# A hybrid decoder step on eight cores: the start-up loads and products cut into quarters, and one attention step reordered

### What is the reference?

```python
mod = silu(c) @ w_ada + b_ada                       # 6 vectors: sh1, sc1, ga1, sh2, sc2, ga2
h = rms_norm(x, g_mix) * (1 + sc1) + sh1
q, k, v, q_g, k_g, v_g, r_g, a_low = split(h @ w_in)
o_sb = stick_breaking_attention(q, k_all, v_all)    # softplus of the scores, reversed cumulative sums, exp
o_g = gated_linear_attention(q_g, k_g, v_g, log_sigmoid(a_low @ w_gla_gate + b) / 16)
x = x + ga1 * (concat(o_sb, rms_norm(o_g) * silu(r_g)) @ w_out)
h2 = rms_norm(x, g_ffn) * (1 + sc2) + sh2
x = x + ga2 * (square(relu(h2 @ w_up)) @ w_down)
y = rms_norm(x, g_final)
```

### What does the change do?

The conditioning quarter is laid out in four pieces in memory, each load reads one contiguous piece, and c and the vectors come in one load. The first four tiles go one at a time: conditioning product, copy, turn, one VectorE operation for `mul1`, split; TensorE takes `hi*hi` as soon as the two hi parts are there, then `lo_v`, then `lo_h`. VectorE makes the first `v_hi`. The second half's `mul1` goes ahead of adding the squares; the last four splits of x move into the step that splits `v`, and the adding of squares goes behind it. In attention step five (`s == 4`) the order is written out. In the first feed-forward panel, sums of squares move from ahead of the panel and from `k == 4` to `k == 5` and `k == 7`.

```diff
-    steps = [("early_ada", 0), ("early_rows", 0), ("early_squares", 0), ("early_turn", 0), ("early_mul", 0),
-             ("lead", (0, 1)), ("firsts", (0, 0, 3)), ("early_ada", 1), ("early_rows", 1), ("early_squares", 1), ("firsts", (1, 0, 1)),
-             ("early_turn", 1), ("early_mul", 1), ("firsts", (1, 1, 3)), ("lead", (2, 3)), ("firsts", (2, 0, 3)), ("firsts", (3, 0, 3)), ("squares", (1, 0)),
-             ("x", (1, 0)), ("first", 3), ("ada", 3), ("squares", (0, 1)), ("adds", 0), ("rows", 1), ("first", 4),
-             ("second", 0), ("index", 0), ("turn", 1), ("mul1", 1), ("first", 5), ("x", (0, 1)), job("V", "B", 0), ("squares", (1, 1)), ("x", (1, 1)),
+    steps = [("early_squares", 0), ("early_ada", 0), ("early_rows", 0), ("early_turn", 0), ("lead", 0)]
+    for k in range(4):
+        steps.append(("v_hi", k))
+        if k < 3:
+            steps += [("early_ada", k + 1), ("early_rows", k + 1)]
+        if k == 1:
+            steps.append(("early_squares", 1))
+        steps.append(("v_lo", k))
+        if k < 3:
+            steps.append(("early_turn", k + 1))
+        steps.append(("h_lo", k))
+        if k < 3:
+            steps.append(("lead", k + 1))
+    steps += [("squares", (1, 0)),
+             ("x", (1, 0)), ("first", 3), ("ada", 3), ("rows", 1), ("squares", (0, 1)), ("first", 4),
+             ("turn", 1), ("mul1", 1), ("second", 0), ("first", 5), ("adds", 0), job("V", "B", 0), ("squares", (1, 1)), ("x", (1, 1)),
...
+        if s == 4:
+            steps += [("values", 1), ("job", PLACE["VT", "T", 0]), ("weigh", 2), ("turn_w", 2), ("scan", 3), ("score", 4), ("soften", 4),
+                      ("job", PLACE["VT", "T", 1]), ("sub", 3)]
+            continue
...
+            sp_.dma_start(cvec, c_in).then_inc(s_c, 16)
             load_early(0)
+            load_v(0)
             load_early(1)
+            load_early(2)
+            sp_.dma_start(xraw[0][:, 2:4, :], x_early_in[1]).then_inc(s_xe[1], 16)
+            load_v(1)
+            load_early(3)
...
                     if name == "U0":
                         pe.wait_ge(s_xm, k + 1)
                         pe.wait_ge(s_xn, 2 + k // 2)
-                        if k == 4:
+                        if k == 5:
+                            own_sums(2)
+                        if k == 7:
                             own_sums(3).then_inc(s_ns, 1)
...
+                elif step == "v_hi":
+
+                    pe.wait_ge(s_hh, i + 1)
+                    if i == 0:
+                        pe.wait_ge(s_vh0, 1)
+                    else:
+                        pe.wait_ge(s_vh, i)
+                    for t in range(3):
+                        pe.matmul(bank[job_bank(t)], tokens(t, i)[0], hi_v[:, i, :], start=(i == 0), stop=False, skip_group_check=True)
...
                 elif step == "second":
                     for k in range(4, KD):
                         v_high(k)
+                        h_high(0, k)
...
             dve.memset(eps, EPS).then_inc(s_cd, 1)
+            dve.memset(bank[0], 0.0).then_inc(s_cd, 1)
...
-            dve.memset(bank[0], 0.0).then_inc(s_cd, 1)
...
                 elif step == "second":
-                    for k in range(4, 7):
-                        v_low(k)
+                    for k in range(4, KD):
+                        if k < 7:
+                            v_low(k)
+                        h_low(0, k)
```

More of the change, by code:

```diff
@@ L57 @@
 ADA_AT = {i: n for n, i in enumerate(ADA_ORDER)}
+NEARLY = 4
 ADA_SLOT = (0, 1, 0, 1, 0, 2, 1, 0, 1, 0, 1, 0)
@@ L153, in early_script @@
              ("v_out", 3), job("V", "B", 4), ("x", (2, 0)), ("x", (2, 1)), ("v_out", 4), job("V", "B", 5), ("v_out", 5), ("sums", 2), ("norm", 2), ("split", "G"),
-             ("ada", 1), ("rows", 2), job("V", "B", 6), ("columns", 2), ("turn", 2), ("new", 0), job("V", "B", 7), ("v_out", 6), ("v_out", 7),
+             ("ada", 1), ("rows", 2), job("V", "B", 6), ("columns", 2), ("index", 0), ("turn", 2), ("new", 0), job("V", "B", 7), ("v_out", 6), ("v_out", 7),
              ("own", 0), job("VN", "R", 0), ("ada", 4), job("VB", "S", 0), job("GN", "R", 0), job("VS", "S", 0), ("bias", 0),
@@ L243, in build @@
     out = lambda name, shape: nc.dram_tensor(name, shape, F32, kind="ExternalOutput").ap()
-    x_in, xo_in, c_in = ext("xT", [P, KD * TX]), ext("xo", [P, KD, NO]), ext("cT", [P, KD, 2])
+    x_early_in, x_in = ext("x_early", [2, P, 2, WIDE[0]]), {(c, half): ext(f"x{c}{half}", [P, 4, WIDE[c]]) for c, half in X_STEPS[1:]}
+    xo_in, c_in = ext("xo", [P, KD, NO]), ext("cvec", [P, 2 * KD + NVEC])
     xtok_in = ext("xtok", [STATE_BLKS, P, D])
-    ada_in, vec_in = ext("ada", [len(ADA_ORDER), P, KD, 512]), ext("vec", [P, NVEC])
-    win_in, g_in, v_in = ext("win", [len(WIN), P, KD, PANEL]), ext("wg", [P, KD, GA_COLS]), ext("wv", [2, P, 4, SB])
+    ada_in, ada_early_in = ext("ada", [len(ADA_ORDER), P, KD, 512]), ext("ada_early", [NEARLY, P, KD, 512 // NEARLY])
+    win_in, g_in, v_in = ext("win", [len(WIN), P, KD, PANEL]), ext("wg", [P, KD, GA_COLS]), ext("wv", [4, P, 2, SB])
     gate_in, out_in = ext("wgate", [RANK + 1, GH * GK]), ext("wout", [4, P, KD, PANEL])
@@ L361, in build @@
     modT, mul1, mul2 = sb("modT", [P, 48, 2]), sb("mul1", [P, KD, 2]), sb("mul2", [P, KD, 2])
-    vec, cT, cden = sb("vec", [P, NVEC]), sb("cT", [P, KD, 2]), sb("c_den", [P, KD, 2])
+    cvec, cden, b1 = sb("c_and_vectors", [P, 2 * KD + NVEC]), sb("c_den", [P, KD, 2]), sb("bias_and_one", [P, 4])
+    cT, vec = cvec[:, 0:2 * KD].rearrange("p (k r) -> p k r", r=2), cvec[:, 2 * KD:2 * KD + NVEC]
     gather, eps = sb("gather", [P, 8]), sb("eps", [P, 1])
@@ L376, in build @@
     sem = lambda name: nc.alloc_semaphore(name=name)
-    s_c, s_vec, s_small, s_gw, s_page = sem("c_loaded"), sem("vectors_loaded"), sem("small_loaded"), sem("gate_w_loaded"), sem("page_loaded")
+    s_c, s_small, s_gw, s_page = sem("c_and_vectors_loaded"), sem("small_loaded"), sem("gate_w_loaded"), sem("page_loaded")
     s_x, s_xo, s_s0 = [[sem(f"x{c}_half{h}_loaded") for h in range(2)] for c in range(3)], sem("x_own_loaded"), sem("state_loaded")
@@ L382, in build @@
     s_pages = {"PK": sem("k_pages_loaded"), "PV": sem("v_pages_loaded")}
-    s_xe, s_early = [sem(f"x_early{i}_loaded") for i in range(2)], [sem(f"ada_early{i}_loaded") for i in range(2)]
-    s_ec, s_er, s_et, s_em, s_eg, s_es = (sem("ada_early_summed"), sem("ada_early_rows"), sem("ada_early_turned"), sem("ada_early_mod"),
-                                          sem("early_gains_made"), sem("x_early_squared"))
+    s_xe, s_early = [sem(f"x_early{i}_loaded") for i in range(2)], [sem(f"ada_early{i}_loaded") for i in range(4)]
+    s_ep, s_er, s_eg, s_es, s_vh0 = (sem("ada_early_summed_or_turned"), sem("ada_early_rows"), sem("early_gains_made"), sem("x_early_squared"),
+                                     sem("v_hi_first"))
     s_const, s_idx, s_mk, s_ho = sem("constants_made"), sem("page_index_made"), sem("masks_made"), sem("h_own_made")
@@ L535, in factors, with early_product @@
         return t if i < 4 else t[0:NEW, 0:256]
-    ada_sums, ada_turned = bank[0], bank[0][:, 0:32]
+    ada_sums, ada_turned, early_turned = bank[0], bank[0][:, 0:32], bank[1][:, 400:432]
     def early_ada(q):
-        return whole[0].rearrange("p k c -> p (k c)")[:, 2048 * q:2048 * (q + 1)].rearrange("p (k c) -> p k c", k=KD)
+        return whole[0].rearrange("p k c -> p (k c)")[:, 1024 * q:1024 * (q + 1)].rearrange("p (k c) -> p k c", k=KD)
+    def early_product(step, i):
+        order = [("early_ada", 0), ("early_turn", 0), ("early_ada", 1), ("early_turn", 1), ("early_ada", 2), ("early_turn", 2), ("early_ada", 3),
+                 ("early_turn", 3)]
+        return order.index((step, i)) + 1
     def group_of(i):
@@ L557, in load_x @@
             def load_x(c, half):
[L558 to L561, removed]
+                sp_.dma_start(xraw[c][:, 4 * half:4 * half + 4, :], x_in[c, half]).then_inc(s_x[c][half], 16)
             def load_v(q):
-                sp_.dma_start(raw_v[:, 2 * q:2 * q + 2, :], v_in[q // 2][:, 2 * (q % 2):2 * (q % 2) + 2, :]).then_inc(s_v[q], 16)
+                sp_.dma_start(raw_v[:, 2 * q:2 * q + 2, :], v_in[q]).then_inc(s_v[q], 16)
             def load_early(q):
[L567 to L571, removed]
+                sp_.dma_start(early_ada(q), ada_early_in[q]).then_inc(s_early[q], 16)
             def load_ada(i):
@@ L577, in load_ada @@
                 elif ada_before(n) == [0]:
-                    sp_.wait_ge(s_ec, 2)
+                    sp_.wait_ge(s_ep, early_product("early_ada", 3))
                 elif ada_before(n):
@@ L697, in _ @@
                 elif step == "second":
-                    pool.wait_ge(s_vh, KD)
+                    pool.wait_ge(s_vh, KD - 1)
                     pool.tensor_tensor(lo_v[:, 7], raw_v[:, 7], hi_v[:, 7], ALU.subtract).then_inc(s_vlP, 1)
@@ L1002, in _ @@
                         at_least(pe, s_mod, g - 1)
-                        at_least(pe, s_em, 2)
```

(83 more changed lines are left out.)

### What does the profiler show before the change?

One profiled execution on the slowest core, in us unless ns is written; L12 is line 12 of the kernel. 1 busy time (PEld: TensorE's weight loads), 2 busy tenths in 40 slices (PEclk: granted clock), 3 DMA queues, 4 the chain that ended last, 5 costly groups with the idle time before them and its releaser, 6 DMA issues.

```text
span 436.5 us, 7128 instructions; the slowest of 8 cores (426.5 to 436.5 us)
## 1 busy us (share of the span) xinstructions
PE 405.3 (93%) x3019; PEld 345.7 (79%) x3019; DVE 151.4 (35%) x300; ACT 131.6 (30%) x239; POOL 105.2 (24%) x112
## 2 busy tenths in 40 slices
PE   1788999999999999959997999989899999999995
PEld 0465767458868889958884777879899999999995
DVE  1248551000110355326988577743321111000004
ACT  1365563112101552013666566332421111000002
POOL 3004224691700103738346222401100000000002
PEclk9999999999999999979999899999999999999998
DMA  7999859597772045879905205499989889860001
GB/s 217 295 315 327 290 196 299 170 318 246 272 293 59 2 155 188 208 243 301 316 4 179 113 0 194 134 303 345 315 279 294 286 284 292 265 221 2 2 2 51
DMA packets 14788, 90.29 MB, mean 207 GB/s; under 512 B 2298, under 2 KB 3612, under 8 KB 7204
## 3 DMA queue, kind: packets, MB, share of 16 engines
q1 hardware_dynamic: 13044, 84.84, 58.3%
q0 software_dynamic: 1280, 4.20, 3.5%
q10 hardware_dynamic: 432, 0.79, 0.7%
HBM read 88.45 MB, written 1.38 MB: 206 GB/s over the span
## 4 chain that ended last, share of the span: by engine, by line
PE 78%; DVE 6%; DMA 5%; another core or an unknown queue 3%; SPq 3%; issue 2%; ACT 1%; POOL 1%; DVEq 0%; ACTq 0%
PE psum L968 17%; PE psum L1168 14%; PE psum L790 7%; PE psum L792 6%; PE psum L791 6%; PE psum L853 5%; DMA v_raw<-wv 5%; PE psum L879 5%; PE psum L1007 4%; PE psum L911 1%; PE psum L898 1%; PE psum L975 1%; PE psum L937 1%; PE psum L1111 1%
## 5 line engine op out<-in xcount | busy, mean ns | idle before, releaser
L1168 PE MATMUL psum<-hidden,w_late 128*128 128x136 f32 x512 | 60.0, 279 | 0.0
L1168 PEld LDWEIGHTS psum<-hidden,w_late 128*128 128x128 f32 x512 | 59.6, 190 | 0.0
L968 PE MATMUL psum<-h2T,w_late 128*128 128x136 f32 x448 | 52.1, 279 | 0.0
L968 PEld LDWEIGHTS psum<-h2T,w_late 128*128 128x128 f32 x448 | 52.0, 190 | 0.0
L790 PE MATMUL psum<-hT,w_hiK 128*128 128x384 f32 (+1 forms) x96 | 32.0, 333 | 1.8 <-issue 1.8
L792 PE MATMUL psum<-hT,w_lo 128*128 128x384 f32 (+1 forms) x96 | 31.0, 323 | 2.6 <-issue 2.6
L790 PE MATMUL psum<-v_hi,hT 128*128 128x512 f32 x64 | 27.6, 431 | 5.7 <-DVE v_lo L1417 3.8
L748 POOL TENSOR_TENSOR pa_z<-pa_z,pa_sums 128x1024 f32<-128x1024 f32 x9 | 21.2, 2359 | 45.2 <-DVE pa_sums L1643 45.2
L791 PE MATMUL psum<-hT,w_hiK 128*128 128x384 f32 (+1 forms) x96 | 31.0, 323 | 0.0
L853 PEld LDWEIGHTS psum<-h_own,w_raw 128*128 128x128 f32 x224 | 28.9, 203 | 2.5 <-issue 2.4
L783 POOL TENSOR_SCALAR h2T<-x,vec 128x136 f32<-128x136 f32 x8 | 3.1, 382 | 113.8 <-DVE x L1717 113.5
(11 more groups left out here) (301 smaller groups left out, 701.5 us busy)
## 6 DMA issues: line engine op xcount, KB each, us to landing
ada_whole<-ada SPq DMA_DIRECT2D x11, 2048.0 KB, 9.6
w_late<-wup SPq DMA_DIRECT2D x16, 1024.0 KB, 9.5
w_late<-wdown SPq DMA_DIRECT2D x16, 1024.0 KB, 5.8
w_raw<-win SPq DMA_DIRECT2D x9, 1024.0 KB, 7.5
w_late<-wout SPq DMA_DIRECT2D x4, 1024.0 KB, 8.7
x_raw<-xT SPq DMA_DIRECT2D x3, 768.0 KB, 19.4
ada_whole<-ada SPq DMA_DIRECT2D x2, 1024.0 KB, 10.8
v_raw<-wv SPq DMA_DIRECT2D x4, 512.0 KB, 18.0
```

The source lines that it names most:

```text
L968: last = pe.matmul(bank[late_banks(q) + m][:, 0:width], w_[:, k, m * P:(m + 1) * P], x[:, k, :], start=(k == 0), stop=(k == KD - 1), skip_ ...
L1168: last = pe.matmul(bank[m][:, 0:NO], w_[:, k, m * P:(m + 1) * P], hidden[:, 2 * i + k, :], start=(i == 0 and k == 0), stop=(i == 15 and k ...
```

### What were the times without the change?

| | before |
|---|---|
| three timed runs | 441.61, 442.65, 491.37 us; median 442.65 us |
| profiled execution: time, span of its slowest core | 438.2 us, 436.5 us |
| busy: TensorE, VectorE, ScalarE, GpSimd | 405.3 (93%), 151.4 (35%), 131.6 (30%), 105.2 (24%) us |
| bytes moved in the first 60 us | 15.98 MB, 266 GB/s |
| TensorE's waits in the first 60 us | 9.6 (start), 0.5, 2.6 and 1.2, 1.9 us |
| share of the DMA engines busy, 8 to 48 us | 0.94 to 1.01 |

### What happened to the run time?

The edit hardly moved the run time (+0.45%).

Over 34 executions each the changed kernel took 441.58 us in the median and the kernel before 439.69 us; the ratio is 1.0045 with a 95% interval of 1.0024 to 1.0065, so the change costs about 2 us: under 2%, but clear of the noise. The profiled execution of the changed kernel took 438.75 us, with a span of 437.0 us.

The account below looks back on a forecast made before the run. The prediction took TensorE, busy 93% of the span, to bound the kernel. Its terms, -0.3 - 0.5 + 1.0 - 1.3, summed to about -1.1 us; it forecast 441.2 us, range 437.5 to 443.8.

Parts of the forecast that it names:

- First products sooner, some 3 us: At the start: the wait of 9.6 us shrinks, and the first panel's products come some 3 us earlier.
- A new wait of about 3 us there: Before the column sums: additions behind the splits put the sums at 46.1 us, so TensorE waits about 3 us.
- TensorE is early, then waits about 3 us: the gain is 0 to 1 us: Start up to the column sums: gain 0 to 1 us, more only if loads land earlier; counted as -0.3 us.
- the strongest way to the slower side: Behind the new 3 us wait before the column sums: the granted clock drops; 444 us with nothing won from loads.
- Half a us for loads in one piece: Loads in one piece: counted as -0.5 us in the sum.
- Attention step five, with the copy ahead of the scan, loses 1.0 us: Attention step five: next scores wait for masking until about 238 us, 1.1 us of scores come after it; 1 us lost.
- The feed-forward panel, with its column sums moved back, wins 1.3 us: First feed-forward panel: TensorE's wait of 1.46 us is filled with ten products of that panel; 1.3 us won.

### Why was the prediction wrong?

The main cause: the additions of the squares, moved behind the splits of x and v, made TensorE wait 4.17 us for the column sums, and its clock was at the low level (1.2 instead of 2.4 GHz) for 3 to 5 us afterwards, by core. With the start of the change alone the kernel took 1.0042 of the time before (interval 1.0005 to 1.0079), nearly the whole of the change's 1.0045. The additions alone, moved behind the splits in the kernel before, made the median core span 3 us longer on both dies. The additions put ahead again in the changed kernel brought the work behind the second column sums 4.25 us earlier.

- **First products sooner, some 3 us: right in kind, too small.** The panel's first product started at 10.8 us instead of 16.5 us (medians of the cores), and TensorE was ready for the column sums 4.6 us earlier than before (46.19 - 45.74 + 4.17).
- **A new wait of about 3 us there: right in kind, 4.17 us in size.** The additions take what was forecast: 5.25 us from VectorE's first to the sums, forecast 5.3 us. The forecast put the sums at 46.1 us; they were at 45.74 us in the median and 46.85 us on the slowest core. That this is close is luck: it hung them on the last value weights being there at 37.87 us. In the trace after, they landed at 33.9 us in the median (35.9 us before), and nothing waited for them. The sums hang instead on the turn of the second conditioning half on TensorE (34.98 us on the slowest core), the gains made from it (36.23 us), seven alternating splits on ScalarE and a last one on VectorE. That last split took 1.38 us beside a split on GpSimd, where the three before it took 0.61 us each, so by an estimate from these rows the additions began some 0.8 us later for it.
- **"TensorE is early, then waits about 3 us: the gain is 0 to 1 us" was the step that failed.** It put the clock behind the wait at nothing, though the forecast itself named that as the strongest way to the slower side, with fourteen products that had taken 4.97 us behind a wait where later ones took 3.19 us. The term also has the wrong sign by its own working: 46.1 us against 45.76 us before is 0.3 us later, and the sum counted 0.3 us won. The start of the sums did move as forecast (-0.45 us), but the stretch behind them grew from 11.44 to 13.59 us. Filling the wait with 17 useless products, with the sums about as late (46.08 us), brought it back to 11.54 us. So the clock costs 2.1 us, and the start loses 1.7 us instead of winning 0.3.
- **Half a us for loads in one piece: the loads came sooner, the gain was not there.** The first 60 us hold all 15.98 MB in both kernels, but between 8 and 48 us the median core moved 323 GB/s instead of 315. The term had no reason in the forecast, and since the column sums did not wait for a load, nothing of it reached them. How much of the faster loading is the layout and how much the order of the loads was not tested.
- **Attention step five, with the copy ahead of the scan, loses 1.0 us: right**, 0.93 us between the medians of the two kernels (30.39 against 29.46 us); with its old order put back the stretch was 29.48 us. The wait of 2.84 us for the copy went, and one of 3.67 us came for the masking behind the scan.
- **The feed-forward panel, with its column sums moved back, wins 1.3 us: right in kind, 0.8 us in size.** Twenty products ran ahead of the first of these sums, not ten. With the sums put back the wait of 1.46 us returned, and from the first output projection to the end it took 145.68 instead of 144.86 us. Why a wait of 1.46 us was worth only 0.8 us stays open.

The forecast summed up to 1.1 us won. With the clock's 2.1 us put in and the 0.5 us of loads taken out, its sum becomes -0.3 + 2.1 + 1.0 - 1.3 = 1.5 us lost; 1.9 were measured. The forecast time of 441.2 us was close to the 441.58 us measured by luck alone: the kernel before measured 439.69 us over more runs, not the 442.65 us that the forecast started from (and 442.65 - 1.1 would be 441.55).

### What carries over to other kernels?

Work that is gained ahead of a wait is worth nothing if what ends the wait does not move; and where TensorE otherwise runs without gaps, a gap can cost again behind it: here a wait of 4.17 us cost 2.1 us on top. Before moving a reduction off the front of a queue, follow it to the step on TensorE that reads it, and if its lateness cannot be helped, lay other products into the gap. Useless ones gave 2.05 us back here; real ones from later in the order should do better, which was not tried.

### What was not expected of the hardware?

- The fall of the clock behind a wait isn't the same each time. Behind 4.15 to 4.17 us ahead of the column sums it fell on all eight cores, in the changed kernel and in three variants of it with the same start. Behind 3.35 to 3.67 us there (the kernel before with its additions behind) it fell on six of eight. In step five it fell behind the new wait of 3.67 to 3.69 us on every core of four traces, and behind the old one of 2.82 to 2.85 us on 27 of 32 cores of four traces: with the step put back in the changed kernel it stayed up on cores 0 and 2, where the attention's stretch from the keys' sum to the new tokens' values took 27.8 us, and on core 1 the granted clock was 0.50 over the next 5 us, and the stretch took 30.9 us.
- Shorter waits are not safe. In the kernel before, a little ahead of the column sums, waits of 1.91 us left the clock alone on cores 0 and 1, but behind 1.94 and 1.91 us it fell on cores 5 and 7, to 0.66 over the next 5 us. For a part of that time the products started 0.43 us apart instead of 0.23 (core 7, start 45.66 behind 45.24):

```profile
45.24 0.63 PE L791 MATMUL psum<-v_lo,hT 128*128 128x512 f32 x1
45.66 0.63 PE L792 MATMUL psum<-v_hi,hT 128*128 128x512 f32 x1
```

- Work on GpSimd slows VectorE beside it: in the changed kernel the four splits below took 4.47 us beside two additions, in the kernel before 2.20 us with GpSimd idle.

```profile
43.27 4.47 DVE L1447 SCALAR_TENSOR_TENSOR hT<-x_raw,mul,hT 128x384 fp32r<-128x384 f32 x4
```

The Trainium skill, "SBUF — State Buffer", section "SBUF: two separate sides", describes one pair of ports for VectorE and GpSimd that is held for a whole instruction where VectorE reads two inputs from SBUF and GpSimd reads there too; these numbers agree with it. These four splits did not delay the first column sums. The single split ahead of the additions did, by some 0.8 us by the estimate above, and in the kernel before three splits of v took 4.36 us beside the additions, where with the additions moved away they took 1.90 us.
